# Six experts loaded without ranks, 31 written out, and activations stored even features first

**Profiler page.** One profiled execution on the slowest core, in us unless ns is written; L12 is line 12 of the kernel. 1 busy time (PEld: TensorE's weight loads), 2 busy tenths in 40 slices (PEclk: granted clock), 3 DMA queues, 4 the chain that ended last, 5 costly groups with the idle time before them and its releaser, 6 DMA issues. The chain is left out here.

```text
span 940.5 us, 15004 instructions
## 1 busy us (share of the span) xinstructions
PE 877.8 (93%) x6016; PEld 695.0 (74%) x6016; DVE 416.1 (44%) x892; ACT 277.3 (29%) x522; POOL 111.2 (12%) x123
## 2 busy tenths in 40 slices
PE   3798988989999999999999999995899999999997
PEld 3587666777899999999999998884555555555552
DVE  1358345445534343351521266538534344343433
ACT  5336654445620311212121232333111111111122
POOL 0000000000000000000000021021232333323330
PEclk9899999999999999999999999997799999999999
DMA  9945443622213212212223222779999999999948
GB/s 330 352 175 187 153 188 110 192 66 68 66 53 90 76 59 89 88 46 89 68 71 130 68 90 73 240 255 352 383 412 416 415 414 416 413 416 414 415 184 334
DMA packets 73679, 198.83 MB, mean 211 GB/s; under 512 B 11384, under 2 KB 43112, under 8 KB 61080
## 3 DMA queue, kind: packets, MB, share of 16 engines
q1 hardware_dynamic: 65800, 181.71, 51.9%
q0 software_dynamic: 7824, 16.36, 4.6%
HBM read 189.30 MB, written 18.17 MB: 221 GB/s over the span
## 5 line engine op out<-in xcount | busy, mean ns | idle before, releaser
L810 PE MATMUL pair<-w_ug,xgT 128*64 128x256 f32 x1184 | 138.3, 387 | 1.2 <-ACT xgT L947 1.2
L1904 DVE TENSOR_TENSOR lo<-raw,hi 128x2048 fp32r<-128x2048 f32 (+3 forms) x32 | 69.4, 2168 | 114.0 <-ACT hi L1721 113.2
L1721 ACT CAST hi<-raw 128x2048 fp32r<-128x2048 f32 (+3 forms) x31 | 53.8, 1734 | 218.1 <-PE pair L1345 202.1
L1343 PE MATMUL pair<-hT,hi 128*128 128x320 f32 x512 | 116.7, 309 | 0.0
L1345 PE MATMUL pair<-hT,lo 128*128 128x320 f32 x512 | 116.7, 309 | 0.0
L1341 PE MATMUL pair<-hT,hi 128*128 128x320 f32 x512 | 116.6, 309 | 0.0
L810 PEld LDWEIGHTS pair<-w_ug,xgT 128*64 128x64 f32 x1184 | 84.8, 139 | 42.0 <-issue 4.5
L1341 PEld LDWEIGHTS pair<-hT,hi 128*128 128x128 f32 x512 | 85.6, 188 | 0.2 <-issue 0.2
L1345 PEld LDWEIGHTS pair<-hT,lo 128*128 128x128 f32 x512 | 85.7, 188 | 0.0
L1343 PEld LDWEIGHTS pair<-hT,hi 128*128 128x128 f32 x512 | 85.5, 188 | 0.0
L829 PE MATMUL pair<-w_dn,actT 128*64 128x512 f32 x296 | 71.7, 605 | 1.3 <-issue 1.3
(11 more groups left out here) (350 smaller groups left out, 1467.4 us busy)
## 6 DMA issues: line engine op xcount, KB each, us to landing
w_ug<-in_w_up SPq DMA_DIRECT2D x32, 1024.0 KB, 21.6
w_ug<-in_w_gate SPq DMA_DIRECT2D x32, 1024.0 KB, 24.3
w_dn<-in_w_down SPq DMA_DIRECT2D x32, 1024.0 KB, 21.2
raw<-in_w_in SPq DMA_DIRECT2D x20, 1024.0 KB, 5.3
ada_a<-in_w_ada SPq DMA_DIRECT2D x14, 1024.0 KB, 11.3
raw<-in_w_ada SPq DMA_DIRECT2D x10, 1024.0 KB, 6.3
ya<-expert_rows SPq DMA_DIRECT2D x5, 1024.0 KB, 9.1
raw<-in_w_conv_out SPq DMA_DIRECT2D x4, 1024.0 KB, 5.0
```

Of the source, the lines that this page charges most:

```text
L810: x = pe.matmul(bank[2 + d % 2][g * SL:(g + 1) * SL, 0:DE], xgT[d % 2][:, k, h * SL:(h + 1) * SL], w_ug[r][:, g, h, k, :], start=(n == 0), ...
L1343: pe.matmul(o, st[0], m[1], start=False, stop=False)
L1721: act.copy(hi[n % 2][:, 0:size], raw[n % 4][:, 0:size]).then_inc(hi_done, 1)
L1904: dve.tensor_sub(lo[n % 2][:, 0:size], raw[n % 4][:, 0:size], hi[n % 2][:, 0:size].bitcast(F32)).then_inc(lo_done, 1)
```

**Old kernel.**

- median of 3 runs: 943.6 us (942.42 to 944.73)
- profiled execution: 942.75 us, span 940.5 us
- TensorE (PE) busy: 877.8 us, 93%
- VectorE (DVE) busy: 416.1 us, 44%
- ScalarE (ACT) busy: 277.3 us, 29%
- GpSimd (POOL) busy: 111.2 us, 12%
- mean granted TensorE clock: 0.981
- weights of the experts: 96 loads of 1024 KB

**Computes.**

```python
def hier_moe(h, lw):            # 4 groups of 8 experts, top 2 within the best group
    t = h.reshape(-1, D_MODEL)
    p_grp = softmax(t @ lw['w_grp'])
    p_g, g_idx = lax.top_k(p_grp, 1)
    e_logits = (t @ lw['w_exp']).reshape(-1, N_GROUPS, EXP_PER_GROUP)
    sel = jnp.take_along_axis(e_logits, g_idx[:, :, None], axis=1)[:, 0]
    top_w, top_i = lax.top_k(softmax(sel), TOP_K)
    top_w = p_g * top_w / sum(top_w)
    combine = ...               # weight of each of 32 experts for each token
    a = jnp.einsum('td,edf->tef', t, lw['w_up'])        # 1024 x 256 per expert
    g = jnp.einsum('td,edf->tef', t, lw['w_gate'])
    act = jax.nn.silu(g) * a * combine[:, :, None]
    return jnp.einsum('tef,efd->td', act, lw['w_down'])  # 256 x 1024 per expert

x = x + gate2 * hier_moe(RMSNorm(x) * (1 + scale2) + shift2)
y = RMSNorm(x)
```

**Modification.** Experts 0 to 5 instead of 0 to 3 are loaded before the ranks are known, and some of the early loads are issued in another order. Thirty-one experts are written out; ranks 6, 7 and 8 get extra tiles (3, 2 and 2 tiles in all), at places 10, 15 and 20, so that again 35 tiles are written out. The loop is left with one expert and the spilled tiles; its count of turns is even and at least two, now with room for one spilled tile in the first turn. The loop loads weights for both tiles of a turn. VectorE stores the product of up and SiLU with the even features first, so that TensorE's two transposes read contiguous columns and VectorE reads its two inputs with a stride of two.

```diff
-PRE = 4
-HEAD = 30
-HEAVY = {4: 9, 5: 13, 6: 17, 7: 21}
-CAP = {4: 3, 5: 2, 6: 2, 7: 2}
+PRE = 6
+HEAD = 31
+HEAVY = {6: 10, 7: 15, 8: 20}
+CAP = {6: 3, 7: 2, 8: 2}
...
-    c[:, K_EVEN + 1:K_EVEN + X_MAX // 2 + 1] = np.arange(0, X_MAX, 2)
+    c[:, K_EVEN + 1:K_EVEN + X_MAX // 2 + 1] = np.arange(1, X_MAX, 2)
...
         sp.wait_ge(piece_used, N_MIX + 3)
-        for p in range(2, PRE):
+        for p in range(2, 4):
             load_ug(p, p)
 
+        sp.wait_ge(piece_used, N_MIX + 4)
+        load_ug(5, 5)
         sp.wait_ge(s_mixe, 2 * NT)
         load_down(0, 0)
+        load_down(2, 2)
         sp.wait_ge(s_h2g, NT)
...
         sp.wait_ge(s_lg, NT)
-        for p in range(1, PRE - 1):
-            load_down(p, p)
+        load_ug(4, 4)
+        load_down(1, 1)
+        rows_stored(sp)
+        load_down(4, 4)
...
         sp.wait_ge(s_extra, RANKED)
-        ex4 = ranked(PRE)
-        load_ug(ex4, 4)
-        ex5 = ranked(PRE + 1)
-        load_ug(ex5, 5)
-        rows_stored(sp)
-        load_down(ex4, 4)
-        ex6 = ranked(PRE + 2)
+        ex6 = ranked(PRE)
         sp.wait_ge(s_ug, LAST[0] + 1)
         load_ug(ex6, 0)
         sp.wait_ge(s_rdy, 3)
         load_down(3, 3)
-        load_down(ex5, 5)
+        load_down(5, 5)
...
             wait_alone(pe, s_act, nth(j0, d))
-            pairs_of = act_v[d % 2][:, :].rearrange("s (p f) -> s f p", f=2)
             for f in range(2):
-                x = pe.transpose(bank[4][:, f * SL:(f + 1) * SL], pairs_of[:, f, :], ident[0:SL, 0:SL])
+                x = pe.transpose(bank[4][:, f * SL:(f + 1) * SL], act_v[d % 2][:, f * P:(f + 1) * P],
+                                 ident[0:SL, 0:SL])
...
-            dve.tensor_mul(act_v[d % 2][:, :], bank[2 + d % 2][0:SL, 0:DE], sa[d % 2][:, :]).then_inc(s_act, 1)
+            up_, silu_ = (t.rearrange("s (p f) -> s f p", f=2) for t in (bank[2 + d % 2][0:SL, 0:DE], sa[d % 2][:, :]))
+            dve.tensor_mul(act_v[d % 2][:, :].rearrange("s (f p) -> s f p", f=2), up_, silu_).then_inc(s_act, 1)
```

More of the change, by code:

```diff
@@ L79 @@
 LAST = {p: d for d, (p, label) in enumerate(SCHED)}
-assert S % 2 == 1 and HEAD % 2 == 0 and max(label for p, label in SCHED) < TILES
+assert S % 2 == 1 and HEAD == NE - 1 and HEAD % RING < RING - 1 and max(label for p, label in SCHED) < TILES
 HD = D // 2
@@ L490, in extra_of @@
         eng.wait_ge(s_extra, EXTRA)
-        return eng.value_load(extra_i[0:1, 0:1], min_val=2, max_val=X_MAX + 2)
+        return eng.value_load(extra_i[0:1, 0:1], min_val=2, max_val=X_MAX)
     def rows_stored(eng):
@@ L1042, in dve_moe @@
         link(dve.tensor_scalar(room, rank, float(PRE), None, ALU.is_ge))
-        link(dve.scalar_tensor_tensor(out=room, in0=rank, scalar=float(PRE + 4), in1=room, op0=ALU.is_lt, op1=ALU.mult))
+        link(dve.scalar_tensor_tensor(out=room, in0=rank, scalar=float(PRE + len(HEAVY)), in1=room, op0=ALU.is_lt, op1=ALU.mult))
         link(dve.tensor_add(room, room, q4))
```

**Forecast.** The prediction took TensorE, not the loads, to bound the expert stage from about 670 us. It summed 943.6 + 2 - 2 to 943.6 us, shaded to 943.2, 8 times in 10 between 939.0 and 949.0.

**After the run.** Slower: a run takes 0.62% more time than it did.

The changed kernel takes 950.1 us (median of 11, 948.50 to 955.11) against 944.7 us of the kernel before (median of 11, 942.20 to 948.34). The ratio is 1.0062, with a 95% interval of 1.0046 to 1.0078: slower by 5.4 us of the medians.

A forecast was written before the change was run, and what follows sets the result against it.

The forecast's parts named there:

- the slack is about 7 us: Expert stage's end: last up and gate weights, issued at 871.0 us, land some 27 us later; their matmuls start at 904.9 us.
- a backlog of 3 us stays inside it: End of the expert stage: the load backlog grows by some 3 us, within about 7 us of slack.
- The transfers at 415 GB/s and TensorE without waits: Expert stage from about 670 us: transfers are full but a little ahead; TensorE bounds it at 6.53 us a tile.
- keep 37 tiles: Expert stage: the tile count stays at 37 if at most one tile is spilled.
- one load more out of 33: Expert stage: weights are loaded 33 times, not 32, adding 3.15 MB, 7.6 us at 415 GB/s.
- Loads fill what is free before 665 us, about 5 us: Before the expert stage: loads of experts 4 and 5 use free transfer time, about 2 MB or 5 us.
- The first gather: Start of the expert stage: with queues filled earlier it may come 1 to 3 us later, delaying the first tile: +2 us.
- +2 and -2 us: TensorE's chain: +2 us from the later first gather, -2 us from cheaper activation transposes over 37 tiles.
- The transposes: Activation transposes in each tile: even features first saves 0.03 to 0.07 us a tile, 1.2 to 2.5 us in 37.
- The backlog outgrows the slack, some 947 us: End of the expert stage: a way to a slower kernel, some 947 us; slower as a whole had chance 0.28.

**Why the prediction was wrong.**

It forecast 943.2 us, no difference or slightly faster, within 939 to 949 us; the change takes 950.1 us.

- The main cause of the 5.4 us: expert 4 has 80 tokens and needs a second tile of 64. The change fixes it among the first six experts without room for that tile, so the tile moved from among the written-out tiles to the loop at the end. Every expert from place 22 of the order on is therefore needed one tile (6.4 us) earlier, and the weights of places 27 to 30 are late. TensorE waits 4.3 us for them, and one of those tiles takes 5.36 in place of 3.67 us. With that tile back in place, 32 experts loaded and all else kept the kernel took 945.5 us without one wait for weights. With the new schedule and without the early loads it took 947.8 us, against 941.8 with the activations' new order alone.
- The step that failed: "the slack is about 7 us", and with it the conclusion that a backlog of 3 us stays inside it. The working took 27 us from issue to landing for the last pair of loads, from medians of 22 to 24 us over the kernel. The up half of that pair does take 26.7 us, but the gate half takes 30.0 us: it lands at 902.1 us and is needed at 904.9, a slack of 2.8 us. For the four experts ahead of it the slack was 6.4, 4.8, 3.1 and 3.4 us. The transfers at 415 GB/s and TensorE without waits were read rightly, but two resources full at once are a warning, not a proof that one has room. With only the cheaper transposes, 941.8 us, TensorE already waited 1.3 us for weights.
- A term that was put at nothing: the change was said to keep 37 tiles, and it does, but the place of the spilled tile was not counted. The added backlog was counted as one load more out of 33, less what the early loads gain. The 33rd load comes behind the late ones and costs nothing that a run showed: fetching 24 KB in place of its 3 MB left the kernel at 951.2 us (4 executions). What counts is how many tiles of work stand before each expert: 6.4 us of them were taken away, against slacks of 2.8 to 6.4 us.
- "Loads fill what is free before 665 us, about 5 us" failed. By the stretches, 644 to 680 us moved 12.9 MB before (378 GB/s in 644 to 650) and 12.1 MB after (408 GB/s there). The free time was used up to 655 us. But packets under 2 KB, which before moved at 650 to 655 us while little else was wanted, now moved among the loads, at 247 to 279 GB/s with the engines full; and with six full buffers the transfers ran at 298 GB/s in 670 to 680 us, where they ran at 414 before.
- The first gather: 1 to 3 us later was forecast, and 5.7 us of wait came, 4.1 us at tile 1. That earlier loads delay it was right; the size was taken from the median gather of 6.9 us, while this one took 9.4 us from issue to transposes. The faster tiles pay for it (-3.8 us). The prediction let +2 and -2 us cancel; both terms came at twice that size, and that they still cancelled is luck. With three early loads held until the gather landed, the 9.4 us fell to 5.7, and the kernel took 950.8 us, since the waits for weights grew from 4.3 to 7.8 us; the hold delays weights too, so that no run here moves the gather forward alone. With the fifth extra tile in place the same hold gave 943.1 us against 945.5.
- The Trainium skill, "DMA: Bandwidth & Descriptors", section "Queues, rings and completion order", says that each DMA engine alternates between its queues by packets. The trace doesn't show it as fair here: the gather was issued at 658.43 us, and up to 664 us the other queue held the engines alone. In the kernel before, a gather issued at 659.27 us moved its first packets between 661 and 662 us. The trace doesn't show when the gather's descriptors were ready, so the reason stays open. The row is that of 659 to 662 us after the change:

```profile
q1 hardware_dynamic: 243, 0.82, 103.8%
```

- The transposes: 0.03 to 0.07 us a tile was forecast, the step fell by 0.11 us, 4 us in 37 tiles. The price was taken from loads of 128 partitions in the mixer (188 ns); with 64 partitions and contiguous columns a load takes 136 ns.
- "The backlog outgrows the slack, some 947 us" was named as a way to the other side. That is the case that came; slower had a chance of 0.28, and the range ended 1 us short.

**What to carry to other kernels.**

When transfers are at their full rate and the engine shows no waits, take the margin from the landing times of the very loads in the tail, the slower of each pair, and not from a median over the kernel. Do it for each of the last loads and not for the last alone: here they had 2.8 to 6.4 us. In a ring of buffers, extra work on one set of weights is time for the transfers: moving such a tile behind the light ones makes every load between the two places due a tile earlier, with hardly a change in what is due before it. A shorter wait at the start, bought by holding weights back, was worth nothing while the last weights set the end (950.8 us against 950.1), and about 2.4 us where the tail had room (943.1 against 945.5).

**What the runs showed of the hardware.**

- TensorE's granted clock fell after three short waits. From 680 to 885 us it is 1.00 (2.4 GHz), and in 885 to 892 us, behind waits of 0.85, 1.12 and 2.03 us, 0.76, a part of it at the lower level of 1.2 GHz; the tile there took 5.36 us. With the 33rd load all but left out the same came again: behind waits of 0.95, 1.36 and 1.82 us the tile took 5.36 us. But in the run with the schedule alone five waits of 0.4 to 1.7 us, and in that with three loads held five waits of 1.3 to 1.8 us, left all those tiles at 3.67 us, so the length of a wait alone doesn't tell.

```profile
880.00:885.00 5.00, 5.00 (x36) 2.41 (x32) 0.42 (x1) 0.96 (x2) 2.02 (x2) 1.00 1.02 416
885.00:892.00 7.00, 4.97 (x31) 3.02 (x32) 2.13 (x4) 0.00 (x0) 1.01 (x1) 0.76 1.03 416
```

- A weight load of 64 x 128 in f32 takes 204 ns when every second column is read and 136 ns on contiguous ones. The Trainium skill, "SBUF — State Buffer", sections "Specifications (TRN2)" and "Door 1: The DMA port swizzle", says that two accesses to one 16-byte line suffice for full speed and that a stride of up to 4 fp32 is free; at a stride of two this trace shows a third less time without it, and the measurement decides. VectorE's product with both inputs at a stride of two took 417 ns, the same as with contiguous ones.
